# Two tiles in each weight transfer: 2 MB instead of 1 MB through a ring of ten slots

## The edit

Tiles 2 to 203 are read two at a time: the host lays two tiles side by side in a row of 16 KB per partition (then again 512 bytes of gap), and one transfer fills two neighbouring slots of the ring. It is issued once TensorE has done with what both slots held, and TensorE waits for the whole pair before it uses the first tile of it. Tiles 0 and 1 and the eight of `w_out` stay single transfers. The order of bytes in the queue, the ring's size and all compute instructions are the same.

```diff
-    stream = dram("in_stream", (shared, P, UNITS * UC + GAP))
+    stream = dram("in_stream", (shared // 2, P, 2 * UNITS * UC + GAP))
...
+        def paired(t):
+            return 2 <= t < shared
+        def issued(t0, t1):
+            return [t for t in range(t0, t1) if not (paired(t) and t % 2)]
+        def landing(t):
+            first = t - t % 2 if paired(t) else t
+            return s_raw[first % RAW], 16 * len([n for n in issued(0, first + 1) if n % RAW == first % RAW])
...
             def load(t):
-                if t >= RAW:
-                    sp.wait_ge(s_mm, UNITS * (t - RAW + 1))
-                src = stream[t, :, 0:UNITS * UC] if t < shared else w_out[t - shared]
...
-                sp.dma_start(raw[:, t % RAW, :], src).then_inc(s_raw[t % RAW], 16)
+                last = t + 1 if paired(t) else t
+                if last >= RAW:
+                    sp.wait_ge(s_mm, UNITS * (last - RAW + 1))
+                landed = s_raw[t % RAW]
+                n0 = t % 2 * UNITS * UC
+                if paired(t):
+                    dst = raw[:, t % RAW:t % RAW + 2, :].rearrange("p t n -> p (t n)")
+                    sp.dma_start(dst, stream[t // 2, :, 0:2 * UNITS * UC]).then_inc(landed, 16)
+                elif t < shared:
+                    sp.dma_start(raw[:, t % RAW, :], stream[t // 2, :, n0:n0 + UNITS * UC]).then_inc(landed, 16)
...
-            for t in range(2, X_AFTER):
+            for t in issued(2, X_AFTER):
                 load(t)
...
-            for t in range(X_AFTER, TILES):
+            for t in issued(X_AFTER, TILES):
                 load(t)
...
-                    pe.wait_ge(s_raw[t % RAW], (t // RAW + 1) * 16)
+                    pe.wait_ge(*landing(t))
```

More of the change, by code:

```diff
@@ L507, in load @@
             def load(t):
-                if t >= RAW:
-                    sp.wait_ge(s_mm, UNITS * (t - RAW + 1))
-                src = stream[t, :, 0:UNITS * UC] if t < shared else w_out[t - shared]
[L511 to L514, removed]
-                sp.dma_start(raw[:, t % RAW, :], src).then_inc(s_raw[t % RAW], 16)
+                last = t + 1 if paired(t) else t
[8 more added lines that the diff above has]
+                    sp.dma_start(raw[:, t % RAW, :], stream[t // 2, :, n0:n0 + UNITS * UC]).then_inc(landed, 16)
+                elif t < TILES - 1:
+                    sp.dma_start(raw[:, t % RAW, :], w_out[t - shared]).then_inc(landed, 16)
+                else:
+                    sp.dma_start(raw[:, t % RAW, 0:UC], w_out[t - shared, :, 0:UC]).then_inc(landed, 16)
+                    sp.dma_start(raw[:, t % RAW, UC:], w_out[t - shared, :, UC:]).then_inc(s_last, 16)
             sp.dma_start(xs_prm[:, :], x_own_t).then_inc(s_own, 16)
@@ L1549 @@
     stream = tiles([unit(g, i) for g, i in units[:shared]])
+    stream = stream.reshape(-1, 2, P, UNITS * UC).transpose(0, 2, 1, 3).reshape(-1, P, 2 * UNITS * UC)
     stream = np.concatenate([stream, np.zeros((*stream.shape[:2], GAP), np.float32)], 2)
```

## The program it belongs to

```python
xn, memn = rmsnorm(x, norm_g[l]), rmsnorm(mem, mem_norm_g[l])
s_u, s_z, c_h, c_b, c_c, c_z, a_q, a_k, a_v, a_z, m_q, m_z = split(xn @ w_in[l])
y_ssm  = ssm_branch(s_u, ..., w_glu[l]) * silu(s_z)
y_conv = conv_branch(c_h, c_b, c_c, conv_w[l]) * silu(c_z)
y_att  = swa_branch(a_q, a_k, a_v, ...) * silu(a_z)
y_mem  = mem_branch(m_q, memn, w_mem_kv[l], ...) * silu(m_z)
for bi, yb in enumerate((y_ssm, y_conv, y_att, y_mem)):
    gate = sigmoid(xn @ w_merge[l, bi] + b_merge[l, bi])
    merged = merged + gate * (yb @ w_branch[l, bi])
x = x + merged @ w_out[l]
```

## Where the time went without the edit

| | before |
|---|---|
| median of 3 runs | 691.01 us (690.99 to 691.53) |
| the profiled execution, its own time | 694.3 us |
| its span on the slowest core (core 1) | 692.4 us (all cores: 687.6 to 692.4) |
| TensorE matmul busy | 615.7 us, 89% |
| bytes moved by the core's DMA engines | 229.32 MB, mean 331 GB/s |
| TensorE's idle time before the tiles' matmuls, put down to `in_stream` transfers | 32.2 us, 25 times |
| the same, put down to `in_w_out` transfers | 8.7 us, 6 times |

### Profiler output for the unedited kernel

The page is one execution under the profiler, slowest core; times in us unless marked ns, Lnnn a source line. Parts: engine busy times, 40 slices in busy tenths (PEclk is TensorE's granted clock), DMA queues, the critical chain, the costliest instruction groups (busy, mean ns, idle before and its releaser), DMA issues.

```text
span 692.4 us, 7025 instructions; the slowest of 8 cores (687.6 to 692.4 us)
## 1 busy us (share of the span) xinstructions
PE 615.7 (89%) x3030; PEld 239.1 (35%) x3030; DVE 128.7 (19%) x194; ACT 78.4 (11%) x139; POOL 147.9 (21%) x200
## 2 busy tenths in 40 slices
PE   1899979999999999999999999999994599975665
PEld 0233323333333334433443445533431333321133
DVE  3010003050070200100000000004069391201100
ACT  1030002000200051200002122212100000100000
POOL 4203030000293100032000111039547451000000
PEclk9999998888888889999999999999999699999999
DMA  8999999999999999999999999999999999999995
GB/s 263 331 344 342 341 328 335 346 342 339 340 333 341 340 345 338 298 303 325 339 344 340 337 339 338 343 342 338 339 333 341 343 346 334 334 340 343 342 342 179
DMA packets 32415, 229.32 MB, mean 331 GB/s; under 512 B 4048, under 2 KB 4336, under 8 KB 4992
## 3 DMA queue, kind: packets, MB, share of 16 engines
q1 hardware_dynamic: 31392, 226.96, 96.6%
q10 hardware_dynamic: 992, 1.91, 1.0%
HBM read 228.58 MB, written 0.27 MB: 331 GB/s over the span
## 4 chain that ended last, share of the span: by engine, by line
PE 72%; DMA 21%; DVE 3%; POOL 2%; issue 1%; SPq 1%; ACT 0%; POOLq 0%; DVEq 0%
PE acc L586 33%; PE acc L620 19%; DMA raw<-in_stream 16%; PE acc L599 4%; DMA raw<-in_w_out 4%; PE side L692 2%; PE acc L603 2%; DVE own_w L1298 2%; PE side L729 2%; PE acc L609 2%; PE acc L593 1%; PE side L720 1%; PE acc L816 1%; PE acc L578 1%; SPq L515 1%
## 5 line engine op out<-in xcount | busy, mean ns | idle before, releaser
L586 PE MATMUL acc<-raw,xs_prm 128*64 128x512 f32 x960 | 242.7, 645 | 17.7 <-DMA raw<-in_stream 10.7
L586 PEld LDWEIGHTS acc<-raw,xs_prm 128*64 128x64 f32 x960 | 66.3, 145 | 160.8 <-issue 139.2
L620 PE MATMUL acc<-raw,m_cols 128*128 128x512 f32 x128 | 65.2, 657 | 2.9 <-DMA raw<-in_stream 2.9
L620 PE MATMUL acc<-raw,x_own 128*128 128x512 f32 x96 | 51.1, 629 | 0.0
L620 PEld LDWEIGHTS acc<-raw,m_cols 128*128 128x128 f32 x128 | 24.9, 205 | 41.0 <-issue 40.0
L620 PE MATMUL acc<-raw,x_lo 128*128 128x512 f32 x64 | 37.0, 663 | 0.0
L1416 POOL TENSOR_TENSOR tab<-decay,cosines 128x512 f32<-128x512 f32 x4 | 5.1, 1263 | 131.7 <-PE side L720 86.4
L599 PE MATMUL acc<-raw,xs_prm 128*64 128x512 f32 x128 | 31.9, 608 | 0.0
L430 POOL TENSOR_SCALAR stat<-stat 128x2 f32<-128x2 f32 (+2 forms) x5 | 1.0, 196 | 134.1 <-DVE stat L1212 85.8
L1298 DVE TENSOR_TENSOR_SCAN own_w<-ssm_par,own_z 128x64 f32<-128x64 f32 x64 | 26.7, 492 | 2.6 <-POOL own_z L1497 2.6
L620 PEld LDWEIGHTS acc<-raw,x_own 128*128 128x128 f32 x96 | 18.5, 199 | 23.5 <-issue 23.3
(11 more groups left out here) (286 smaller groups left out, 533.0 us busy)
## 6 DMA issues: line engine op xcount, KB each, us to landing
raw<-in_stream SPq DMA_DIRECT2D x204, 1024.0 KB, 18.7
raw<-in_w_out SPq DMA_DIRECT2D x7, 1024.0 KB, 28.4
mem_rows<-in_mem SPq DMA_DIRECT2D x1, 2048.0 KB, 18.8
x_rest<-in_x_rest_t SPq DMA_DIRECT2D x1, 1536.0 KB, 31.3
bc<-in_ssm_bc ACTq DMA_DIRECT2D x1, 1024.0 KB, 11.3
raw<-in_w_out SPq DMA_DIRECT2D x2, 512.0 KB, 28.5
xs_prm<-in_x_own_t SPq DMA_DIRECT2D x1, 697.0 KB, 6.3
bias<-line_dram ACTq DMA_DIRECT2D x2, 256.0 KB, 10.7
```

Of the source, the lines that this page charges most:

```text
L586: last = pe.matmul(acc[half[h], g.banks[0], :], y[:, i, :], w[h], start=first, stop=final and not g.gate)
L620: last = pe.matmul(acc[:, b, :], a, w[k], start=kt == 0, stop=kt == g.kts - 1)
```

## Expected

Tile arrival was taken to bound the kernel until 110 us, gapless TensorE to 330 us, then the queue at full rate to the end. The sum was 691.0 - 5.5 + 5 = 690.5 us, range 684 to 696.

## Timing with the edit

Faster: a run takes 0.7% less time than it did.

| | before | after |
|---|---|---|
| median of 6 runs each | 691.37 us | 687.26 us |
| ratio after to before | | 0.993, 95% interval 0.9917 to 0.9943 |
| slowest core of the profiled execution | 692.4 us (core 1) | 684.8 us (core 2) |
| fastest core of it | 687.6 us | 681.7 us |
| DMA packets of the tile queue | 31,392 | 16,848 |

A forecast was written before the change was run, and what follows sets the result against it.

The forecast's parts named there:

- two terms of about 5 us: Whole kernel: 5.5 us saved by fewer packets in the tile queue, against 5 us lost because TensorE and queue wait for pairs.
- What goes: Tile queue: 101 transfers with 16 signal packets each and 12,928 row packets merged away; 5.5 us of gain kept in all.
- two stretches led by the queue: Until 110 us and from 330 us, 358 us of 690 in all: only there is the packet saving kept.
- What is added: At 110 and 330 us: waiting for whole pairs costs about 3.1 us each; 5 us of the 6.2 taken.
- the turns at 110 and 330 us: Where the lead passes from tile arrival to gapless TensorE, then back to the queue at full rate; about 3.1 us each.
- nothing before 330 us absorbs it: From 110 to 330 us TensorE is busy without a gap, so its 3.1 us later start is not made up.
- The strongest way to the other side: Clearly faster, 684.5 us: row packets have a real fixed cost, while coarseness costs 4 us; chance of faster 0.39.
- the 10.5 us: Tile queue, in the clearly faster case: the full saving that comes back if a row packet's fixed cost is real.

## Looking back

### Why the prediction was right in the time and wrong in its terms

**The time.** 690.5 us was predicted, within 684 to 696, as a wash of two terms of about 5 us; measured were 687.26 us, 0.993 of before. The range held. The sum called it nearly unchanged, with chances of 0.39 for faster and 0.38 for slower, and it was faster, because one of the two terms did not show. That the time came within 3.2 us of the forecast is partly luck: the gain was put 1.6 us too high and the loss about 5 us too high.

**The main cause.** The kernel is faster because the tile queue moves its bytes faster. In the stretch from 330 to 660 us, where its engines were busy for 0.997 of the time both before and after, a core moved 112.08 MB before and 112.72 MB after, 0.57% more, and each engine's packets sum to 673.5 us instead of 677.4. That is 3.9 us of the measured 4.8 (interval 3.9 to 5.7). TensorE's clock is not the reason: the two cores that kept full clock before the change moved 111.98 and 111.97 MB. What points to the length of the rows are the runs of the queue with no computation at all: rows of 16 KB moved 0.41% more than the transfers of before, while transfers of 2 MB made of rows of 8 KB moved 0.40% less. In the whole kernel, on a third chip, rows of 16 KB in place of 8 KB in the same transfers of 2 MB were worth 2.9 us on cores without a slow stretch (692.7 against 695.6 us). The waits by pairs alone, with the transfers of before, gave such cores 0.4 and 0.6 us on two chips.

**What goes: 3.7 us of signals and 0 to 12 us of row packets, of which 5.5 us stay.** The mechanism (fewer signals, and rows of 8 KB merged into rows of 16 KB, so less work for the DMA engines) held, the prices were off. A signal packet was priced at 37 ns, the mean of 128 packets of another queue, taken for packets of about 0.5 KB; they are a mix, from 4 bytes (48 of them, 9 ns each) to 2 KB (16, 141 ns each). The signals' own records say 9 ns, and their term is 0.9 us in place of 3.7. A pair of rows merged saves about 3 ns (2 x 384.3 against 765.6), 2.4 us over all packets, in place of up to 15 ns each. The sum of what the engines do fell by 3.9 us. The prediction then cut its gross gain, since only two stretches led by the queue would keep it; in the profiled execution after the change the ring fills nowhere (340 GB/s from 255 to 330 us on average over the cores), so nothing of the gain was lost there.

**What is added: 5 us of coarseness at the turns at 110 and 330 us.** The prediction let TensorE wait for a whole pair at 110 us, and let a queue that had stopped for a full ring start again later at 330 us, 3.1 us each. This is the step that failed. The first half is visible: the transfer that TensorE waits for landed at 113.60 us instead of 109.55. But "nothing before 330 us absorbs it" was wrong. A late TensorE matters to the queue only if the ring fills, and in these traces it filled only where TensorE was slowed; the full ring in the profile of before (317 GB/s from 255 to 330 us, engines 0.97 busy) stood behind 160 us of clock 0.81, and the two cores of the same execution that kept full clock moved 333 GB/s there with the DMA engines 0.99 to 1.00 busy and TensorE pausing. So on such a core there is no turn at 330 us at all. The prediction took one execution's clock for a trait of the kernel. With the waits by pairs and the old transfers, the cores without the slow stretch ended at medians of 689.4 and 692.5 us on two chips, against 689.8 and 693.1 us of the kernel before beside them: coarseness cost them nothing that shows.

Under the slow stretch it is another matter. Where it fell just ahead in the changed kernel too, on two cores, the queue moved 303 and 307 GB/s from 255 to 330 us against 310 to 323 GB/s on the six such cores of before: against each chip's own pace of 336 and 340 GB/s, 6.5 and 7.4 us lost against 3.8 to 6.6 us. Those two cores ended 6.4 us after the undisturbed ones of the same execution, the six of before 3.1 us after theirs, both on average. Over all executions the same way holds (medians of 8 to 10 us lost to one such stretch before the change, 14 to 17 us in the kernels that wait by pairs), though no trace says where in the kernel most of these stretches fell. So the coarseness that the prediction priced seems to be paid only where the clock is low for long, and there it may take all of the gain back.

**The strongest way to the other side** (faster, 684.5 us, by a real fixed cost of a row packet with coarseness at 4 us) was the side that came, but by other terms: 3.9 us of the 10.5 us saved, and nothing instead of 4 us for coarseness.

On TensorE's lower clock the Trainium skill, in "TensorE: Matmul & The Clock Gate", under the HAM clock gate, describes a peak-current limiter that takes a whole die to 13/16 of full speed once three of its cores run dense matmuls. The level agrees with the 0.81 of these traces; the whole die does not: before the change cores 0 and 1 had it from 109 to 268 us while cores 2 and 3 of the same die stayed at 1.00.

**What stays open.** On a third chip, where the changed kernel was measured once more, it was at 0.9969 with an interval that includes no change, and its cores free of the slow stretch moved 110.9 to 111.7 MB from 330 to 660 us, no more than the 111.2 to 111.5 MB of the kernel with pair waits and rows of 8 KB in transfers of 1 MB, though on average 0.4% more than transfers of 2 MB with such rows (110.7 to 110.9); without the slow stretch they ended 0.4 us ahead of the kernel before. So the 0.4 to 0.6% of the first profiles and of the queue alone is no constant of the hardware. Why longer rows move faster was not tried. With the rows the layout in memory changed (half as many gaps of 512 bytes, and the two rows of a partition side by side instead of 1 MB apart), and no run separates the two.

### What to carry to other kernels

Where a queue keeps its engines busy to the end, the bytes per row are worth a try before the bytes per transfer: with the queue alone rows of 16 KB moved 0.8% more than rows of 8 KB in transfers of the same size, while the larger transfers by themselves lost 0.4%. Try it on more than one chip: the whole change was worth 4.8 us on one and 0.4 us on another. Price a packet by its own kind in the records, not by the mean of a queue that mixes sizes. Before a full buffer in a profile is built into a sum, look at the clock of that stretch on all cores: if some cores have full clock and no full buffer, it belongs to the execution and not to the kernel.

### What the runs showed of the hardware that was not expected

Transfers that cover 64 of the 128 partitions ran at 217 to 221 GB/s from 35 to 300 us, with all engines busy, against 340 GB/s for 128 partitions, though both halves of a pair of tiles were queued one right behind the other; the kernel took 1,040 us. The Trainium skill, in "DMA: Bandwidth & Descriptors", section "Where 436 GB/s comes from", puts SBUF behind 16 ports of 256 bits at 850 MHz, 435 GB/s in all. If 64 partitions reach half of them, that is an estimate of 218 GB/s, and the trace agrees in that stretch. It does not in the last third, where five of the eight cores moved 248 to 281 GB/s from 600 to 900 us with the same transfers; why was not looked into.

The granted clock of 0.81, between the two levels of 1.2 and 2.4 GHz, came in stretches of about 160 us in four of the seven profiled executions with TensorE at work on full-rate transfers, on four to eight cores and always on two neighbouring cores (0 and 1, 2 and 3, and so on) within 1 us, from 21, 109, 119, 161, 328 or 372 us, in kernels before and after alike; in the first profile of the changed kernel it came in pieces of 3 to 18 us on all cores (on core 0 of 15 us, from 154, 178, 219 and 583 us). A core that had it in the middle of the kernel (371 us) ended 19 us after its undisturbed neighbours.
